# Moving the four decay-row operations of a FoX head behind its gate on VectorE

**Profile.** How to read it: one execution, slowest core, us unless ns; L and a number is a source line. 1 busy time by engine, 2 the same in 40 slices (tenths; PEclk the granted TensorE clock), 3 DMA queues, 4 the chain that set the end, 5 groups by cost and what they waited for, 6 DMA issues and landing times.

```text
span 3458.9 us, 42225 instructions
## 1 busy us (share of the span) xinstructions
PE 3362.8 (97%) x16745; PEld 2960.7 (86%) x16745; DVE 2294.8 (66%) x3039; ACT 1080.5 (31%) x1102; POOL 961.8 (28%) x417
## 2 busy tenths in 40 slices
PE   7999999998989989999999999999999999999999
PEld 5777788887878889999998998998998999888887
DVE  4666541112038887878288788878887877888776
ACT  5233233333231224343322222222322222222232
POOL 4333333333424343343322122122122122120000
PEclk9999999999999989999999999999999999999999
DMA  3222222223222234444698888898888888987665
GB/s 134 86 79 79 85 73 86 73 74 133 97 85 85 99 105 174 150 174 171 231 340 303 309 327 305 308 332 300 310 320 310 318 313 306 329 316 279 239 234 182
DMA packets 153932, 713.50 MB, mean 206 GB/s; under 512 B 12032, under 2 KB 72448, under 8 KB 73984
## 3 DMA queue, kind: packets, MB, share of 16 engines
q1 hardware_dynamic: 116992, 444.12, 36.0%
q0 software_dynamic: 36864, 268.45, 21.2%
HBM read 674.51 MB, written 38.01 MB: 206 GB/s over the span
## 4 chain that ended last, share of the span: by engine, by line
PE 61%; issue 24%; DVE 7%; POOL 6%; DMA 1%; ACT 1%; POOLq 0%; SPq 0%; DVEq 0%; ACTq 0%
PE bank L349 10%; PE bank L351 10%; PE bank L350 10%; PE bank L373 9%; PE bank L374 9%; PE bank L372 9%; POOL wl L335 5%; PE bank L1566 2%; DVE arena L1202 1%; DVE gh L1197 1%; DVE wl L1210 1%; DVE gl L1177 1%; DVE gl L1174 1%; DMA gate_scratch<-arena 1%; DVE acc L1286 0%
## 5 line engine op out<-in xcount | busy, mean ns | idle before, releaser
L349 PE MATMUL bank<-xh,wh 128*128 128x384 f32 (+1 forms) x3184 | 1150.6, 361 | 4.7 <-POOL wl L335 4.0
L351 PE MATMUL bank<-xh,wl 128*128 128x384 f32 (+1 forms) x3184 | 1132.1, 356 | 0.0
L350 PE MATMUL bank<-xl,wh 128*128 128x384 f32 (+1 forms) x3184 | 1131.4, 355 | 0.0
L329 ACT ACTIVATE wh<-raw 128x2048 fp32r<-128x2048 f32 x345 | 659.8, 1912 | 937.0 <-PE bank L374 704.7
L335 POOL TENSOR_TENSOR wl<-raw,wh 128x2048 fp32r<-128x2048 f32 x134 | 621.1, 4635 | 1069.3 <-ACT wh L329 1069.3
L1210 DVE TENSOR_TENSOR wl<-raw,wh 128x2048 fp32r<-128x2048 f32 x211 | 482.9, 2289 | 265.7 <-ACT wh L329 265.6
L349 PEld LDWEIGHTS bank<-xh,wh 128*128 128x128 f32 x3184 | 602.4, 189 | 50.4 <-POOL wl L335 4.4
L350 PEld LDWEIGHTS bank<-xl,wh 128*128 128x128 f32 x3184 | 602.1, 189 | 45.4 <-issue 1.9
L351 PEld LDWEIGHTS bank<-xh,wl 128*128 128x128 f32 x3184 | 601.4, 189 | 45.7
L374 PE MATMUL bank<-wh,gl 128*128 128x512 f32 x1008 | 392.8, 390 | 0.0
L373 PE MATMUL bank<-wl,gh 128*128 128x512 f32 x1008 | 392.6, 390 | 0.0
(11 more groups left out here) (182 smaller groups left out, 2796.7 us busy)
## 6 DMA issues: line engine op xcount, KB each, us to landing
raw<-in_u SPq DMA_DIRECT2D x128, 1024.0 KB, 4.8
raw<-in_v SPq DMA_DIRECT2D x128, 1024.0 KB, 5.2
raw<-in_w_in SPq DMA_DIRECT2D x57, 1024.0 KB, 4.7
gate_scratch<-arena SPq DMA_DIRECT2D x12, 2048.0 KB, 7.2
arena<-gate_scratch SPq DMA_DIRECT2D x32, 768.0 KB, 7.6
raw<-in_w_out SPq DMA_DIRECT2D x16, 1024.0 KB, 4.7
raw<-in_w_pq SPq DMA_DIRECT2D x16, 1024.0 KB, 4.7
act_scratch<-arena SPq DMA_DIRECT2D x44, 192.0 KB, 1.9
```

The source lines that it names most:

```text
L329: nc.scalar.activation(wh[s][:], raw[s][:], ACT.Copy).then_inc(hi_done, 1)
L349: nc.tensor.matmul(dst, w_h[:, c], xh[:, c, 0:width], start=(c == 0), stop=False)
L350: nc.tensor.matmul(dst, w_h[:, c], xl[:, c, 0:width], start=False, stop=False)
L351: last = nc.tensor.matmul(dst, w_l[:, c], xh[:, c, 0:width], start=False, stop=(c == KC - 1))
```

**Starting point.**

| what | value |
|---|---|
| time, median of 3 runs | 3459.24 us (3456.32 to 3460.64) |
| the profiled execution | 3460.64 us, span 3458.9 us |
| TensorE matmul (PE) busy | 3362.8 us, 97% |
| VectorE (DVE) busy | 2294.8 us, 66% |
| ScalarE (ACT) busy | 1080.5 us, 31% |
| GpSimd (POOL) busy | 961.8 us, 28% |
| granted clock of TensorE, mean | 0.99 |

**Reference program.**

```python
q_f = rmsnorm(heads(proj[..., o:o + D_FOX], N_FOX_HEADS), q_norm_g); o += D_FOX
k_f = rmsnorm(heads(proj[..., o:o + D_FOX], N_FOX_HEADS), k_norm_g); o += D_FOX
v_f = heads(proj[..., o:o + D_FOX], N_FOX_HEADS); o += D_FOX
gate_f = jax.nn.sigmoid(proj[..., o:o + D_FOX]); o += D_FOX
...
log_f = jax.nn.log_sigmoid(f_logit)
c = jnp.cumsum(log_f, axis=1).transpose(0, 2, 1)
...
logits = logits + c_q[..., :, None] - c_k[..., None, :]
```

**Patch.**

`decay_dve(h)` is taken out of its place between the copy of q and the copy of the turned v, and is called for every head right before `rms_dve(h)`. For head 0 (p is None) it keeps its place in the order. For heads 1 to 7 it now stands behind `turned_dve(p)` and `gate_dve(p)`. The operations and their operands are the same.

```diff
@@ -990,7 +990,6 @@
                                             ALU.add).then_inc(freed[0], 1)
                 copy_out(1, q_raw, h, 4)
                 if p is not None:
-                    decay_dve(h)
                     vtok_dve(p)
                 copy_out(2, k_raw, h, 4)
                 if p is not None:
@@ -1010,7 +1009,7 @@
                     dve.wait_ge(csum_done, 2)
                     nc.vector.tensor_tensor(csum, csum, csum_hi.bitcast(F32), ALU.subtract).then_inc(csum_done, 1)
                     dve.wait_ge(csum_done, 3)
-                    decay_dve(h)
+                decay_dve(h)
                 rms_dve(h)
```

**After the run.** Change in run time: +0.51%.

The changed kernel takes 3476.64 us (median of 6 runs, 3472.35 to 3479.63) against 3459.48 us for the kernel before: a ratio of 1.0051, 95% interval 1.0038 to 1.0064. It is slower by 17 us. The profiled execution has a span of 3474.3 us, where before it was 3458.9 us.

What follows compares the result with a forecast made beforehand. TensorE, busy 97% of the span, was taken to bound the kernel: 4.37 us of delay less 2.39 us slack, about 2.0 to 2.1 us a head, over seven heads gives 14 to 15.5 us. Forecast 3474 us, range 3468 to 3479.

Steps and rivals of the forecast that it cites:

- What bounds: TensorE, busy 97% of the span, sets the end; the four operations' old place during a projection GEMM costs nothing that matters.
- The main cause: Behind the gate product, GpSimd's split (341.72 to 346.31) holds the first moved operation to 346.59; the others end at 348.05.
- The sum of a head: In heads 1 to 7, qn and kn come 4.37 us late; less 2.39 us slack, TensorE waits about 2.0 us.
- hand-over: Addition to TensorE's wait before each head's logits, raising it from about 2.0 to 2.1 us.
- nothing behind the heads gives the time back: After the seven heads, later TensorE work only follows on, so their 14 to 15.5 us stay lost.
- The rival: Moved operations not held: 1.93 us of work delays the reciprocals 0.53 us, slack swallows it, 3459 us; chance of same 0.08.

Runs made afterwards that it cites:

- the four variants: Four edits of the changed kernel: decay multiplies in the gate's idle gap, 3459.65 us; RMS roots before the split, 3458.31; wait filled with matmuls, 3476.49; one multiply late, 3464.04.

**Why the prediction was right.**

The forecast was 3474 us in a range of 3468 to 3479; measured were 3476.64 us.

**What bounds.** The prediction said that only what makes TensorE wait counts, and that the four decay multiplies cost nothing in their old place, during a projection GEMM. That held: with the four put into the idle gap ahead of the gate product, where none of them is long, the time was 3459.65 us, that of the kernel before, although VectorE's busy time was 32 us less. In the changed kernel the busy time fell by 18 us, from 2294.8 to 2276.8, while the kernel became 17 us slower. An operation counts as busy while it is held, and 14.6 of the 18 us are another hold that went: in the kernel before, the first multiply of each head's probabilities (128x128) ran beside GpSimd's split of a weight tile and took 2.35 us, and in seven of eight heads of the changed kernel it ran behind the split and took 0.27 us. TensorE did not wait for it in either kernel.

**The main cause.** It read the one multiply of 4.81 us among three of 0.48 us as held out of SBUF by GpSimd's split of a weight tile, and looked for the split that runs at the new place. That is the cause of the measured slowdown: it makes the normed q and k 4.42 us late, and TensorE waits 1.94 us for them in each of seven heads. In the changed kernel the first of the four takes 4.39 us and ends 0.27 us after GpSimd's split. With the four left in their new place and only ScalarE's order turned round, so that the split began 4.12 us behind the start of the gate product instead of 0.13, all four took under 0.5 us and the kernel took 3458.31 us: taking the collision away took away all of the loss. The Trainium skill, in "SBUF — State Buffer", section "SBUF: two separate sides", says that VectorE and GpSimd share one pair of SBUF ports under an exclusive lock, held for a whole instruction, so that whoever comes second "fully blocks", and that on VectorE it bears on instructions in a 2-port performance mode or with two SBUF inputs. The trace agrees with the blocking: VectorE's multiply ended 0.27 to 0.29 us after GpSimd's instruction in all seven heads. In which mode the multiplies ran no run here shows.

**The sum of a head.** It took the hold to GpSimd's end and three more multiplies, less the idle time in front of the reciprocals: 4.37 us of delay; 4.42 were measured. Less the slack of 2.39 us between the normed q and k and the next logits, it gave 2.0 us a head, 2.1 with a hand-over. The heads grew by 2.2 us, of which 1.94 is the wait in the trace. Seven heads give 15.4 us. With only one of the four late, the delay was 2.95 us, which less the slack is 0.56; the heads grew by 0.72 us, and the kernel took 3464.04 us, 4.7 more than before: the same subtraction at another size. In both kernels a head grew by 0.16 to 0.17 us more than delay less slack, where the prediction allowed 0.1.

**The part that was missed.** The prediction had no term for TensorE's clock. In two of the seven heads of the profiled execution it was granted at half of 2.4 GHz for some 3 us of the logits, after the wait of 1.94 us, and those heads took 56.34 and 56.18 us instead of 54.55, 3.4 us together. 7 x 2.2 + 3.4 = 18.8 us is what the FoX heads grew by (18.2, and 0.5 by which the first head had begun earlier). That the slow matmuls made these heads longer is in the trace; that the wait brought the low clock on is likely and not shown. For it speaks that no head was at half the clock in the one profiled execution with the wait filled by 1.8 us of matmuls whose result is not used, in the one with waits of 0.46 us, or in the three kernels without the wait. But five of the seven waits of 1.94 us were not followed by it either, and with the wait filled the kernel took 3476.49 us, no less than without. The Trainium skill, in "TensorE: Matmul & The Clock Gate", section "What's actually happening", describes a clock of two levels, 1.2 and 2.4 GHz, set by how busy the engine has lately been; the trace agrees with the two levels, as 0.50 and 1.00 of granted clock. It was the range of 3468 to 3479 us that covered this term, not the sum.

**What stays open.** The median rose by 17.2 us, 1.8 more than 7 x 2.2. That fits a clock that is down in about one head of an execution, but it was counted in one profiled execution only, and the times do not tell it apart from their spread: 25 runs of the kernel before lie between 3455.23 and 3462.77 us. Why two of seven equal waits were followed by a low clock is open too. The prediction also said that nothing behind the heads gives the time back. In the profiled execution everything behind the FoX heads took 2994.1 us, where the kernel before took 2997.0 and the four variants 2995.4 to 2997.2. At the end of the stick-breaking heads the changed kernel is still 18.2 us behind (the last operation of VectorE on them starts at 810.19 us against 791.96), so the difference arises in what follows them, and its cause is open; it is smaller than the spread of the runs.

**The rival.** It was that the long multiply had some cause of its own and that 1.93 us of work would vanish in the slack. Half of that is true: without the split beside them the four took 1.9 us and vanished in the slack of 2.39 us. But the long duration did not belong to one multiply: it passed to whichever one stood beside the split.

**What to carry to other kernels.**

When one of several equal VectorE operations is ten times longer than the others, look at what GpSimd runs at that moment; the long one moves with the collision, not with the line. Before an operation is moved into an idle gap, lay GpSimd's timeline over the gap: here the gap ahead of the gate product took four multiplies for nothing, and the gap behind it, less than 5 us later, cost 17 us. A delay is worth what is left after the slack at the engine that sets the end, times the passes of the loop. Once a hold has used up the slack, each further operation behind it costs its full length. And a wait of that engine can cost more than its own length when its clock falls.

**What the runs showed of the hardware.**

The granted clock of TensorE was down after a wait as short as 1.94 us, ahead of which the engine had been busy without a break for some 50 us, and it fell in some heads and not in others: two of seven waits of equal length were followed by it. In one of them the fall came with the end of the wait (the first two lines), and in the other only behind 1.6 us of matmuls (the last two). The columns are us, the busy time of TensorE, its weight loads, VectorE, ScalarE and GpSimd, the granted clock of TensorE as a share of 2.4 GHz, the DMA share and GB/s:

```profile
363.80:365.90 2.10, 0.20 (x1) 0.00 (x0) 2.09 (x3) 1.86 (x2) 0.00 (x0) 1.00 0.00 0
365.90:366.80 0.90, 0.86 (x5) 0.86 (x5) 0.00 (x0) 0.54 (x1) 0.29 (x1) 0.53 0.00 0
...
146.00:147.60 1.60, 1.53 (x9) 1.22 (x10) 0.50 (x3) 1.02 (x3) 0.96 (x1) 0.97 0.00 0
147.60:150.90 3.30, 3.30 (x7) 1.25 (x5) 0.79 (x2) 1.24 (x4) 3.30 (x1) 0.50 0.00 0
```

Seven waits of up to 0.5 us, where only one of the four multiplies was late, were not followed by a low clock: it was 1.00 over the logits of all seven heads, and the six distances between gate products were 53.06 to 53.19 us.

GpSimd's split (128x2048, 4.6 us) held a multiply of 8 partitions to its end, and no less an addition of 128: that of the gate (128x512) took 4.69 us where it began 0.2 us behind a split, and 0.42 us in the last head, where no split ran. Other operations of VectorE were not held beside the same split. The two reciprocals of 128x512 took 6.56 us where they began inside one, at 343.68 us with the split running to 346.31, and 6.57 us where they began behind it; the row maximum of 128x512, read out of PSUM, took 0.69 us in both places.
